# The first projection of an encoder layer: three column groups or two

### Which function is being tuned?

```python
u = rms_norm(x, g_mix_pre)
proj = u @ w_in      # (256, 1024) @ (1024, 4000)
qa, ka, va, cq, ckv, ga, gb = jnp.split(proj, IN_OFFSETS, axis=-1)
# widths: qa 1024, ka 128, va 128, cq 384, ckv 256 + 32 rotary, gates 2 x 1024
qa, ka = rope(qa), rope(ka)
y_a = sliding_window_attention(qa, ka, va)
qb = rms_norm(cq, q_norm) @ w_uq
c_kv, k_pe = split(ckv, [256])
kv = rms_norm(c_kv, kv_norm) @ w_ukv
k_pe = rope(k_pe)
y_b = latent_attention(qb, kv, k_pe)
m = sigmoid(ga) * (y_a @ w_oa) + sigmoid(gb) * (y_b @ w_ob)
x = x + rms_norm(m @ w_out, g_mix_post)
# then an MLP of width 4096
```

### What does the change do?

The 32 rotary key columns go with cq (416 columns, each load in two transfers), and the 256 columns of ckv with k and v (512 columns, in four loads of two k tiles, each in two transfers). GpSimd ropes the rotary keys ahead of the keys and scales ckv after them; ScalarE takes v and k after VectorE has written ckv, and sums the squares of ckv after cq has been turned. The PSUM banks of the following products are exchanged.

```diff
-    [("cq", 4, BQL)] * 2 + [("ckv", 4, BKL + BR)] * 2 + [("kv", 4, 2 * AKV * AD)] * 2
+    [("cqpe", 4, BQL + BR)] * 2 + [("kvc", 2, 2 * AKV * AD + BKL)] * 4
...
+            def load_columns(n, l, row0, k0, k1, done, ranges):
+                width, at = LOADS[n][2], 0
+                for c0, N in ranges:
+                    sp.dma_start(raw[:, n % RAW, k0 * width:k1 * width].rearrange("p (k n) -> p k n", k=k1 - k0)[:, :, at:at + N],
+                                 w_in[l][row0 + k0 * P:row0 + k1 * P, c0:c0 + N].rearrange("(k p) n -> p k n", p=P))\
+                        .then_inc(done, 16)
+                    at += N
+            cq_pe = ((C_CQ, BQL), (C_CKV + BKL, BR))
...
+                for q in range(4):
+                    raw_free(pos, n)
+                    load_columns(n, l, 2 * q * P, 0, 2, raw_full[n % RAW], ((C_KV, 2 * AKV * AD), (C_CKV, BKL)))
...
 GpSimd
-                for name, c0, N in (("cq", 0, BQL), ("ckv", BQL, BKL)):
+                def scale_latents(name, c0, N):
...
+                scale_latents("cq", 0, BQL)
                 if l == 0:
...
                     tables()
...
+                for t in range(TT):
+                    pool.wait_ge(latent_out, pos.count(2 * TT, t + 1))
...
+                    pool_rope(kp.rearrange("p (h c d) -> p h c d", h=1, c=2), 1, BR // 2, t, 2).then_inc(pool_roped, 1)
                 for t in range(TT):
                     pool.wait_ge(proj_out, pos.count(10, 2 * PROJ["kv"] + t + 1))
...
+                scale_latents("ckv", L_CKV, BKL)
...
 ScalarE
-                hi(pos, 11)
-                for t in range(TT):
-                    act.wait_ge(latent_out, pos.count(2 * TT, TT + t + 1))
-                    sum_squares(("ckv", t), 0, latent[:, t, BQL:BQL + BKL]).then_inc(sums_ready, 1)
                 hi(pos, 14)
                 used(pos, 11)
                 for t in range(TT):
-                    v = acc[t][:, AKV * AD:2 * AKV * AD].rearrange("p (g d) -> p g d", g=AKV)
+                    act.wait_ge(latent_out, pos.count(2 * TT, TT + t + 1))
+                    v = acc[2 + t][:, AKV * AD:2 * AKV * AD].rearrange("p (g d) -> p g d", g=AKV)
...
                 turned_hi(pos, ("cq", 0))
                 turned_hi(pos, ("cq", 1))
+                for t in range(TT):
+                    act.wait_ge(latent_out, pos.count(2 * TT, TT + t + 1))
+                    sum_squares(("ckv", t), 0, latent[:, t, L_CKV:L_CKV + BKL]).then_inc(sums_ready, 1)
...
 VectorE
-                for n0, (c0, N, pair, p) in enumerate(((0, BQL, 0, 3), (BQL, BKL + BR, 1, 7))):
+                for n0, (c0, N, pair, p, at) in enumerate(((0, BQL + BR, 0, 3, 0), (L_CKV, BKL, 1, 11, 2 * AKV * AD))):
+                    if l == 0 and n0 == 1:
+                        lo(pos, 11)
+                        take_rest()
                     lo(pos, p + 3)
...
 TensorE
-                for i, p in enumerate(range(4, 8)):
-                    product(pos, p, 4 * (i // 2), s1, pair[1], i == 0, i == 3)
+                for i, p in enumerate(range(4, 12)):
+                    product(pos, p, 2 * (i // 2), s1, pair[1], i == 0, i == 7)
...
-                for i, p in enumerate(range(8, 12)):
-                    product(pos, p, 4 * (i // 2), s1, pair[0], i == 0, i == 3, free=latent_free(0) if i == 0 else None)
...
-                turned_product(pos, 12, pair[1], free=latent_free(1))
+                turned_product(pos, 12, pair[0], free=latent_free(0))
```

More of the change, by code:

```diff
@@ L48 @@
 KQ, KV = BQL // P, BKL // P
+L_PE, L_CKV = BQL, BQL + BR
 C_Q, C_KV, C_CQ = 0, AH * AD, AH * AD + 2 * AKV * AD
@@ L78, in transfers, with parts @@
 def transfers(n):
-    upto = sum(KQ if LOADS[m][0] in ("uqp", "uqn") else 1 for m in range(n % RAW, n + 1, RAW))
-    return upto, sum(KQ if LOADS[m][0] in ("uqp", "uqn") else 1 for m in range(n % RAW, NL, RAW))
+    def parts(m):
+        return {"uqp": KQ, "uqn": KQ, "cqpe": 2, "kvc": 2}.get(LOADS[m][0], 1)
+    return sum(parts(m) for m in range(n % RAW, n + 1, RAW)), sum(parts(m) for m in range(n % RAW, NL, RAW))
 def piece_rows(p):
@@ L128 @@
 PROJ = {n: i for i, n in enumerate(("kv", "uqp", "uqn", "ukv0", "ukv1"))}
-POOL_ROPED = {n: i for i, n in enumerate(("kA", "kpe", "qB"))}
+POOL_ROPED = {n: i for i, n in enumerate(("kpe", "kA", "qB"))}
 GATED = {n: i for i, n in enumerate(("g0", "g1", "g2", "g3", "oa0", "ob0", "oa1", "ob1"))}
@@ L382, in _ @@
             sp.dma_start(x[:, 0, 0:COL], x_d[0, 0:P, 0:COL]).then_inc(x_half, 16)
+            def load_columns(n, l, row0, k0, k1, done, ranges):
[6 more added lines that the diff above has]
+            cq_pe = ((C_CQ, BQL), (C_CKV + BKL, BR))
             for k0, k1 in (piece_rows(0), piece_rows(1)):
-                sp.dma_start(raw[:, 0, k0 * BQL:k1 * BQL].rearrange("p (k n) -> p k n", k=k1 - k0),
-                             w_in[0][k0 * P:k1 * P, C_CQ:C_CQ + BQL].rearrange("(k p) n -> p k n", p=P))\
-                    .then_inc(first_loaded if k0 == 0 else raw_full[0], 16)
+                load_columns(0, 0, 0, k0, k1, first_loaded if k0 == 0 else raw_full[0], cq_pe)
             sp.dma_start(x[:, 0, COL:D], x_d[0, 0:P, COL:D]).then_inc(x_loaded[0], 16)
@@ L404, in _ @@
                 n = 0
-                for c0, N in ((C_CQ, BQL), (C_CKV, BKL + BR), (C_KV, 2 * AKV * AD), (0, COL), (COL, COL)):
+                for h in range(2):
+                    if l > 0 or h > 0:
+                        raw_free(pos, n)
+                        load_columns(n, l, h * COL, 0, 4, raw_full[n % RAW], cq_pe)
+                    if l == 0 and h == 1:
+                        sp.dma_start(x[:, 1, :], x_d[0, P:2 * P, :]).then_inc(x_loaded[1], 16)
+                    n += 1
+                for q in range(4):
+                    raw_free(pos, n)
+                    load_columns(n, l, 2 * q * P, 0, 2, raw_full[n % RAW], ((C_KV, 2 * AKV * AD), (C_CKV, BKL)))
+                    if l == 0 and q == 1:
+                        for src, (c, k) in list(zip((g_mix_pre, g_mlp_pre, q_norm, kv_norm), GAINS))[1:]:
+                            sp.dma_start(gain_rest[DEPTH * (c - KD):DEPTH * (c - KD + k), :],
+                                         src.rearrange("l (k p) -> (l k) p", p=P)).then_inc(rest_loaded, 16)
+                    n += 1
+                for c0, N in ((0, COL), (COL, COL)):
                     if n == 8:
@@ L420, in _ @@
                             sp.dma_start(sink_in[:, :], sinks_d[l].partition_broadcast(P)).then_inc(sinks_loaded, 16)
[L421 to L428, removed]
+                        load(pos, n, w[h * COL:(h + 1) * COL, c0:c0 + N], wait=n != 6)
                         n += 1
@@ L587, in _ @@
                         g.tensor_tensor(rows, rows, rstd[:, c:c + 1].to_broadcast([P, N]), ALU.mult).then_inc(latent_scaled, 1)
+                scale_latents("cq", 0, BQL)
                 if l == 0:
-                    pool.wait_ge(rstd_ready, 3 * TT)
+                    pool.wait_ge(rstd_ready, 2 * TT)
                     tables()
@@ L601, in _ @@
                 for t in range(TT):
+                    pool.wait_ge(latent_out, pos.count(2 * TT, t + 1))
+                    kp = latent[:, t, L_PE:L_PE + BR]
+                    pool_rope(kp.rearrange("p (h c d) -> p h c d", h=1, c=2), 1, BR // 2, t, 2).then_inc(pool_roped, 1)
+                    pool.wait_ge(pool_roped, pos.count(6, 2 * POOL_ROPED["kpe"] + t + 1))
+                for t in range(TT):
                     pool.wait_ge(proj_out, pos.count(10, 2 * PROJ["kv"] + t + 1))
@@ L606, in _ @@
                     g.tensor_scalar(halves[:, :, 1, 1], halves[:, :, 0, 0], -1.0, None, ALU.mult).then_inc(pool_roped, 1)
-                    pool.wait_ge(pool_roped, pos.count(6, t + 1))
-                for t in range(TT):
[L610 to L613, removed]
+                    pool.wait_ge(pool_roped, pos.count(6, 2 * POOL_ROPED["kA"] + t + 1))
+                scale_latents("ckv", L_CKV, BKL)
                 for t in range(TT):
@@ L668, in hi @@
                     if pos.l == 0 and pos.j is None and p == 0:
-                        act.wait_ge(first_loaded, 16)
+                        act.wait_ge(first_loaded, 32)
                     elif p % 2 == 0 or p == 1:
@@ L840, in _ @@
                         s.activation(v_ends[late, 1], v[early], ACT.Copy, scale=rs(("x", t))[early])
-                    s.activation(k_a[:, t, :, 0:AD], acc[t][:, 0:AKV * AD].rearrange("p (g d) -> p g d", g=AKV), ACT.Copy,
+                    s.activation(k_a[:, t, :, 0:AD], acc[2 + t][:, 0:AKV * AD].rearrange("p (g d) -> p g d", g=AKV), ACT.Copy,
                                  scale=rs(("x", t))).then_inc(proj_out, 1)
@@ L856, in _ @@
                 for u in range(2):
-                    nope_copy(qT_b, 4 * u, acc[u])
+                    nope_copy(qT_b, 4 * u, acc[2 + u])
                 hi(pos, 23)
@@ L1077, in multiply_q @@
             def multiply_q(pos, c, u):
```

(27 more changed lines are left out.)

### Where does the old version spend its time?

How to read it: one execution, slowest core, us unless ns; L and a number is a source line. 1 busy time by engine, 2 the same in 40 slices (tenths; PEclk the granted TensorE clock), 3 DMA queues, 4 the chain that set the end, 5 groups by cost and what they waited for, 6 DMA issues and landing times.

```text
span 753.9 us, 11315 instructions
## 1 busy us (share of the span) xinstructions
PE 743.6 (99%) x4194; PEld 640.1 (85%) x4194; DVE 507.0 (67%) x678; ACT 414.6 (55%) x779; POOL 156.6 (21%) x262
## 2 busy tenths in 40 slices
PE   8999999999999999999999999999999999999996
PEld 7999887888798888888889998788888988888885
DVE  5878777567765656656686887866668565565664
ACT  6866675434664544444576866744447454454452
POOL 1980432000130111110128414210003110011110
PEclk9999999999999999999999999999999999999999
DMA  7866633565455555456349584345363646655511
GB/s 259 214 201 216 216 113 114 177 210 168 136 200 193 197 174 198 153 199 210 104 114 247 181 280 137 112 136 184 128 223 134 213 158 221 197 193 177 203 66 56
DMA packets 79501, 132.19 MB, mean 175 GB/s; under 512 B 15290, under 2 KB 21476, under 8 KB 79204
## 3 DMA queue, kind: packets, MB, share of 16 engines
q1 hardware_dynamic: 79188, 131.64, 53.1%
q10 hardware_dynamic: 272, 0.00, 0.0%
HBM read 130.59 MB, written 1.05 MB: 175 GB/s over the span
## 4 chain that ended last, share of the span: by engine, by line
PE 95%; DVE 3%; ACT 1%; issue 0%; POOL 0%; POOLq 0%; ACTq 0%; DVEq 0%
PE acc L1377 16%; PE acc L1379 16%; PE acc L1378 16%; PE tp L1696 6%; PE sc L1696 6%; PE acc L1411 4%; PE sc L1513 4%; PE tp L1352 3%; PE tp L1698 3%; PE sc L1698 3%; PE sc L1454 2%; PE sc L1453 2%; PE sc L1452 2%; PE sc L1377 2%; PE sc L1378 1%; PE sc L1379 1%
## 5 line engine op out<-in xcount | busy, mean ns | idle before, releaser
L1016 DVE TENSOR_TENSOR w_lo<-raw,w_hi 128x1024 fp32r<-128x1024 f32 (+4 forms) x256 | 307.4, 1221 | 167.3 <-ACT w_hi L675 165.6
L675 ACT CAST w_hi<-raw 128x1024 fp32r<-128x1024 f32 (+4 forms) x256 | 251.6, 997 | 182.9 <-PE acc L1379 94.7
L1377 PE MATMUL acc<-w_hi,s_hi 128*128 128x512 f32 x288 | 112.6, 391 | 0.0
L1379 PE MATMUL acc<-w_hi,s_lo 128*128 128x512 f32 x288 | 112.3, 390 | 0.0
L1378 PE MATMUL acc<-w_lo,s_hi 128*128 128x512 f32 x288 | 112.1, 389 | 0.0
L1377 PE MATMUL acc<-w_hi,s_both 128*128 128x512 f32 (+2 forms) x256 | 95.6, 373 | 0.0
L1379 PE MATMUL acc<-w_hi,s_both 128*128 128x512 f32 (+2 forms) x256 | 93.4, 365 | 0.0
L1378 PE MATMUL acc<-w_lo,s_both 128*128 128x512 f32 (+2 forms) x256 | 93.3, 365 | 0.0
L528 POOL TENSOR_TENSOR tok<-relu_h 128x512 f32<-128x512 f32 x32 | 37.0, 1160 | 266.0 <-ACT relu_h L781 244.7
L1696 PE MATMUL tp<-s_both,w_hi 128*128 128x512 f32 x192 | 70.0, 398 | 0.0
L1696 PE MATMUL sc<-s_both,w_hi 128*128 128x512 f32 x192 | 69.9, 398 | 0.0
(11 more groups left out here) (212 smaller groups left out, 1325.0 us busy)
## 6 DMA issues: line engine op xcount, KB each, us to landing
raw<-in_w_mlp_in SPq DMA_DIRECT2D x32, 1024.0 KB, 5.4
raw<-in_w_mlp_out SPq DMA_DIRECT2D x32, 1024.0 KB, 5.0
raw<-in_w_in SPq DMA_DIRECT2D x24, 1024.0 KB, 5.4
raw<-in_w_oa SPq DMA_DIRECT2D x8, 1024.0 KB, 5.0
raw<-in_w_out SPq DMA_DIRECT2D x8, 1024.0 KB, 5.0
raw<-in_w_ob SPq DMA_DIRECT2D x4, 1024.0 KB, 5.0
raw<-in_w_in SPq DMA_DIRECT2D x3, 768.0 KB, 4.8
raw<-in_w_in SPq DMA_DIRECT2D x4, 576.0 KB, 6.4
```

The source lines that it names most:

```text
L675: s.copy(high, src).then_inc(hi_ready, 1)
L1016: v.tensor_tensor(low, src, high, ALU.subtract).then_inc(lo_ready, 1)
L1377: mm(banks[t][:, 0:N], h[:, kk, tk], wh[:, k, :], start=(start and k == 0), stop=False)
L1379: ins = mm(banks[t][:, 0:N], low[:, kk, tk], wh[:, k, :], start=False, stop=(stop and k == b - a - 1))
```

### What were the times without the change?

| what | value |
|---|---|
| median of 3 runs | 755.81 us |
| profiled execution: its time, span | 755.86 us, 753.9 us |
| TensorE (PE) busy | 743.6 us, 99% |
| VectorE (DVE) busy | 507.0 us, 67% |
| ScalarE (ACT) busy | 414.6 us, 55% |
| GpSimd (POOL) busy | 156.6 us, 21% |
| granted TensorE clock | 0.998 |
| chain that ended last | PE 95%, DVE 3%, ACT 1% |

### Did it help?

The edit cost 0.65% of the run time.

The changed kernel took 761.02 us (median of 4 runs, 759.78 to 761.49) beside 755.72 us for the kernel before: a ratio of 1.0065, 95% interval 1.0053 to 1.0077. In five later runs it took 760.04 us (758.9 to 760.36) beside 755.89, a ratio of 1.0056 (1.0042 to 1.0069). So it is 4 to 5 us slower.

The account below looks back on a forecast made before the run. TensorE, 99% busy, was taken to bound the kernel: 755.8 - 1.2 (matmuls) + 0.8 (start) + 2.0 (waits) = 757.4 us, taken as 756.9 for slack in the rings. The range was 753.8 to 759.6 us.

Parts of the forecast that it names:

- The wait in the first layer: TensorE, right after the first layer's q product, waits 1.6 us for key latents; both chains end 2 us beyond 12.5.
- Matmul time: First columns of each layer: fewer, wider matmuls take 19.8 us in place of 20.4, saving 1.2 us in two layers.
- The wait in the second layer: TensorE, right after the second layer's q product, waits 0.4 us for key latents; both chains end near 12.5 us.
- The start: At the start of the kernel, rotary columns in transfers of their own delay the first columns by 0.8 us.
- The slack: Part of the summed loss may vanish in the slack of the rings, so 756.9 us was taken in place of 757.4.

### Why was the prediction right in direction and too small?

The forecast was 756.9 us, slower by 1.1; the kernel took 761.0 beside 755.7, slower by 5.3 (760.0 beside 755.9 in later runs).

**The main cause.** The change scales the key latents (the ckv columns) on GpSimd only after it has roped the keys, and TensorE needs them right after the first q product. In the kernel before, GpSimd had them ready in the first layer at about 36.5 us and TensorE asked at 44.86. In the changed kernel GpSimd ends that chain at 49.06 us, and TensorE, whose program has nothing to put between, stood 2.17 us for it and 1.05 us before for a q piece (a piece of the q weights) that was split late. With the scaling alone moved ahead of the ropes of the keys, the kernel took 756.8 us and the wait was gone; with the q piece split earlier as well, 755.1 us beside 755.9 for the kernel before. Splitting the q piece earlier alone gave 760.3: the wait for the key latents then grew from 2.17 to 3.67 us. So the order on GpSimd is the larger cost, and covers the other.

**The wait in the first layer: the step that failed.** The prediction said that TensorE would ask for the key latents some 12.5 us after the end of the first columns, that the chains of ScalarE and GpSimd would end 2 us beyond that in the first layer, and put the wait at 1.6 us. The mechanism is the one that was measured; the end of GpSimd's chain was mis-sized. It came 16.6 us after the end of the first columns (49.06 less 32.47), 4.1 beyond the 12.5, and TensorE lost these 4.1 us: 2.39 at the key latents, 1.30 over the first q product and 0.41 at the query latents (the cq columns), the last not foreseen at all.

The prediction shows no working for its 2 us, so where it fell short can only be estimated from its own rows. They price the ropes of the keys at 5.8 us and the scaling at 2.78, which leaves 5.9 of 14.5 (12.5 and 2) for what GpSimd does first: the rest of the scaling of the query latents, the tables of cosines and their scaling, the ropes of the rotary keys. That took 7.0 us (32.47 to 39.49), the ropes of the keys 6.8 (39.49 to 46.27), the scaling 2.8 as forecast. So about 1 us was missing in each of the first two.

ScalarE's copies of v and k, later by the change, hold GpSimd up in the second layer only (1.06 us). In the first layer GpSimd waits for no other engine from 19.34 us, where ScalarE hands over the last squares of x, to 49.06: whatever is put ahead of the key latents there comes in full on top, and so does a late start. It came to the query latents 1.0 us later than in the kernel before (30.32 against 29.29) and took 0.7 us longer to scale them (2.77 against 2.06), so TensorE waited for those too. In a second profile of the changed kernel the first group ended 0.87 us earlier (20.24 against 21.11), and TensorE restarted behind the wait 0.89 earlier (48.21 against 49.10).

Part of that work was slowed by VectorE. Roping the first token tile of the keys took 2.26 us (39.49 to 41.75), the second 4.52 (41.75 to 46.27), with one instruction at 1.34 us in place of 0.47. During the first VectorE took the turned query latents, during most of the second it split weight pieces; its timeline in the kernel after:

```profile
39.59 1.65 DVE L1066 SCALAR_TENSOR_TENSOR s_lo<-tp,gain,s_hi 128x128 fp32r<-128x128 f32 x6 [3.40 <-ACT s_hi L720]
42.09 3.87 DVE L1037 TENSOR_TENSOR w_lo<-raw,w_hi 128x1024 fp32r<-128x1024 f32 x4 [0.86 <-ACT w_hi L697]
```

The rows at 39.59 read one input from PSUM and one from SBUF, and GpSimd's instructions beside them kept their 0.46 us; those at 42.09 read two from SBUF. The Trainium skill, "SBUF — State Buffer", section "Who interferes with whom", says that a VectorE instruction with two SBUF inputs contends with a GpSimd instruction that reads SBUF, over a port pair that only one of them can hold; the trace agrees that the GpSimd instruction which came second was held up (1.34 against 0.47 us). The table of cosines shows it too: an instruction of 1.27 us while VectorE split pieces, 0.29 in the kernel before. The kernel before has such rows elsewhere (its ropes of the keys took 5.65 us in the first layer, 40.55 to 46.20), and GpSimd's busy time over the span is the same, 156.4 us beside 156.6. So the loss comes from the order of the work and not from more of it.

**Matmul time: right.** Forecast were 0.6 us less per layer, from a fixed 13 ns per matmul beside 0.41 ns per column. In the second layer the first columns took 0.76 us less (0.48 more in the first group, 1.24 less in the rest), and a matmul of 512 columns took 0.23 us, where 0.226 was estimated. With both waits taken away the kernel is 0.8 us faster than before, a ratio of 0.9988 (0.9979 to 0.9997); its second layer, from 379.54 us to the end, is 0.7 us shorter than the kernel before from 378.90.

**The wait in the second layer: right.** Forecast 0.4 us, measured 0.42, and by the path that was forecast: ScalarE's copies late, GpSimd behind them.

**The start: near the number, its cause not shown.** Forecast 0.8 us; the profiled execution lost about 1.06 (0.17 before the first matmul, and 1.37 in the first group less an estimated 0.48 for its wider matmuls, as in the second layer). The queue does issue later: each added transfer takes about 0.5 us, and the second half of x was issued at 3.72 us in place of 2.70. But with the rotary columns in transfers of their own the first group ended anywhere from 20.19 to 21.19 us over six profiles, and in a variant that left these columns out of the load at 20.32; with both reorderings in place, the medians with and without these transfers are 755.10 and 754.95 us. So the later issue need not cost anything, and what makes some executions end the first group later stays open.

**The slack: not there.** The prediction took off 0.5 us for slack in the rings of weight pieces. None of the lost time came back: the kernel was 4.3 us behind at 50 us and 4.3 behind at the start of the second layer (383.20 against 378.90).

**What stays open.** The profiled execution of the changed kernel, 759.78 us, is explained to 0.1 us. Five of its nine runs lie above it by 0.4 to 1.7 us with a mean granted clock of 0.996 to 0.997, and the other four have 0.998 or 0.999. With the q piece split earlier alone, where TensorE waited 3.67 us, the clock fell to 0.50 behind the wait and cost 1.49 us, and all five runs had 0.995 to 0.997. That the same fall makes the longer runs of the changed kernel is likely, but no trace of the changed kernel caught it. With matmuls whose results nobody reads put into the wait none of five runs was under 0.998, yet the time, 759.85 us, did not differ clearly from 760.04.

### What carries over to other kernels?

An engine that is 21% busy over the span can be full in the stage that counts. Before moving work of such an engine behind other work, read its timeline in that stage: with no idle time in it, the moved work is late by the full length of what was put ahead, each first-layer extra (the tables) counts, and a late start is not made up. When a regrouping forces a new order, order each engine's program by who needs the result first; here that turned a kernel 4 to 5 us slower into one 0.8 us faster.

### What did the runs show that was not expected?

- Taking away TensorE's wait of 1.05 us for the q piece won nothing and lengthened a later idle stretch of TensorE to 3.67 us, behind which the granted clock fell from 1.00 to 0.50; the fall cost 1.49 us. Waits of 1.05 and 2.17 us with matmuls between them (43.37 to 46.9 us) left it at 1.00 in both profiles of the changed kernel.
- A GpSimd instruction of 0.47 us took 1.34 us beside VectorE's splits of weight pieces.
- A transfer of 32 KB takes as long to issue as one of 384 KB, about 0.5 us on the queue, and what follows in program order comes later by that.
